# A Trainium2 transformer block: 336 instead of 352 dense columns in the expert products, and ScalarE makes some one-hot rows

## The chip, the cores and the metric

One core of a Trainium2 chip runs the whole block. The metric is device time in microseconds of one execution. TensorE multiplies matrices, VectorE and ScalarE do the elementwise work, GpSimd (POOL in the profile) issues gathers, SyncE (SP) issues the other copies. Each engine runs its own program in order, and semaphores order the engines among each other.

## The reference, cut to what matters

The first half is an attention mixer and is not touched. The second half is an expert layer with product keys: each of 512 tokens picks 128 of 16384 experts (8 heads, 16 each), with gate g.

```
def block(args):                       # xb tokens, ib chosen experts, gb gates
    ub = u[ib]
    h = jax.nn.gelu(jnp.einsum('ted,td->te', ub, xb), approximate=False)
    vb = v[ib]
    return jnp.einsum('te,ted->td', gb * h, vb)
```

## The kernel before, in words

Tokens lie in four blocks of 128. Blocks 0 to 2 (384 tokens) are done densely: every expert's u row is multiplied with every token, Gelu is taken, the result is multiplied by a gate matrix that is zero where a token did not choose the expert, and the product with v is added to acc. Block 3 is done by gathering the chosen rows (after the dense part has begun). The last PT = 32 tokens of block 2 have their u product from gathered rows as well, so the dense u products have UT = 384 - 32 = 352 columns; their v product stays dense, as their gates are multiplied by the Gelu before the gate matrix is built.

A product in full precision is three matmuls: each weight tile comes by DMA into `raw` (two buffers, 1 MB), ScalarE copies its high part to `wh` (`split_hi`), VectorE subtracts to get the low part `wl` (`lo(k)`, GpSimd in the first half of the kernel). TensorE then runs `gemm`: 16 chunks of three matmuls, 48 a unit (lines 392 to 394). SP loads tile k + 2 once `lo(k)` is done. ScalarE takes Gelu of unit k - 1 and then splits tile k + 1, so the hi part of the next unit is ready some 2.3 us after a unit starts, and its lo part some 4.5 us after.

- Units k = 0 to 67 (`N_PROUNITS`) are u units whose results go to `act_scratch`. Beside units 0 to 8 VectorE finishes the top-k and the lookups that turn positions into expert numbers (`lookup(t, c, half)`: two products and a sum over 1024 elements, four calls for a token block t). `LOOK_AT` and `TURN_AT` say at which unit other blocks are looked up and transposed (`turn_slots` on TensorE, `take_slots` on VectorE).
- The u product of the 32 tokens: 32 tokens x 128 experts lie as 4 x 32 partitions, so PN = 32 gathers of 128 rows of 8 KB. GpSimd issues gather j into one of two buffers (`pair_rows`, in acc, line 739) once dot j - 2 is done, and VectorE multiplies and sums it in `pair_dot(j)` (line 1370). `DOT_UNITS` lists the unit of each dot. Within a unit VectorE's order is written out: lo, one-hots of one gate batch, a lookup, the dots, one-hots of the second batch.
- Units 16 to 63 also build the gate matrix: 96 batches of four tokens, two in a unit. `hot(b)` writes on VectorE one one-hot for four tokens (line 1348) and four weighted one-hot rows `hot_gate` (line 1353: equal to the slot number, times the weight), and TensorE multiplies them after the third and the sixth part of eight of the unit (line 1830; the first batch follows 18 of the 48 matmuls). Unit k's VectorE work makes the batches of unit k + 1. ScalarE copies the results out (line 983), and SP stores 2 MB every fourth unit.
- The loop over 15 groups (`NMAIN`) has four u units and four v units (`chunk_unit`, 36 matmuls of 512 columns, lines 417 to 419) each. SP loads the gates of a group by `load_gates` (line 608) and the gathered tokens' gates by `load_pair_gates` (line 613), then goes on with the weights. VectorE multiplies them (`gate_mult`, line 1449). 17 groups follow in the tail with v units only; their u results were stored ahead.

## Time and profile before

| | |
|---|---|
| median of three runs | 3297.08 us (3296.84 to 3297.39) |
| profiled execution, its own time | 3297.4 us |
| its span, first to last instruction | 3295.7 us |
| mean granted TensorE clock | 0.997 |
| busy share PE, DVE, ACT, POOL | 99%, 69%, 33%, 27% |
| DMA, mean over the span | 231 GB/s |

The span is what the trace covers; 1.7 us lie around it. A matmul's recorded duration is longer than the distance to the next start, because they overlap. In a timeline, a bracket at the end of a line is idle time of that engine before it and what ended it.

### The profile page before, as it was taken

Reading aid. Unit: us, or ns where it says so; the run is one execution under the profiler, and the core shown is the slowest. Engines: PE = TensorE matmul, PEld = TensorE weight load, DVE = VectorE, ACT = ScalarE, POOL = GpSimd, SP = SyncE. Lnnn points to the kernel's source line nnn. Section 1 sums busy time; section 2 is a strip of 40 time slices with the busy share of each in tenths; the row PEclk is TensorE's granted clock in tenths of the full one; section 3 lists DMA queues with packets and bytes.
Section 4 is the critical chain, followed back from the end, with each engine's and each line's share of the span. In section 5 each row is a group of like instructions: output and inputs, shape, how many; then the busy total and the mean of one; then the engine's idle time right before and its main releaser. Section 6 shows DMA issues by size and latency. Waiting matters only on the chain.

```text
span 3295.7 us, 41701 instructions
## 1 busy us (share of the span) xinstructions
PE 3261.8 (99%) x16745; PEld 2869.3 (87%) x16745; DVE 2257.8 (69%) x2862; ACT 1075.8 (33%) x1095; POOL 904.4 (27%) x407
## 2 busy tenths in 40 slices
PE   7999999999999999999999999999999999999999
PEld 6778778887878899999999899989989998888887
DVE  4566541113027897887754888888888888888887
ACT  4232324444232233444443232322322323323221
POOL 4333333333433321010001323222323321223222
PEclk9999999999999999999999999999999999999999
DMA  3222222223223247787557989899988998899988
GB/s 144 86 77 80 85 77 77 77 77 141 98 110 124 89 153 270 258 289 266 225 192 260 344 324 347 330 338 336 349 323 327 345 348 303 328 330 343 339 323 316
DMA packets 178499, 761.97 MB, mean 231 GB/s; under 512 B 30048, under 2 KB 92512, under 8 KB 94048
## 3 DMA queue, kind: packets, MB, share of 16 engines
q1 hardware_dynamic: 136928, 458.67, 38.7%
q0 software_dynamic: 41472, 302.01, 24.7%
q8 instruction: 58, 0.95, 0.1%
q14 instruction: 41, 0.34, 0.0%
HBM read 714.82 MB, written 44.76 MB: 230 GB/s over the span
## 4 chain that ended last, share of the span: by engine, by line
PE 97%; DVE 1%; DMA 1%; ACT 0%; issue 0%; POOL 0%; SPq 0%; DVEq 0%; ACTq 0%
PE bank L392 18%; PE bank L394 18%; PE bank L393 18%; PE bank L417 12%; PE bank L418 12%; PE bank L419 12%; PE bank L1830 3%; PE bank L1685 1%; PE bank L1658 1%; PE bank L468 1%; PE bank L1719 1%; PE bank L1792 0%; PE bank L1732 0%; PE bank L1649 0%; DMA acc<-in_x 0%; DVE wl L1050 0%
## 5 line engine op out<-in xcount | busy, mean ns | idle before, releaser
L392 PE MATMUL bank<-xh,wh 128*128 128x352 f32 (+1 forms) x3184 | 1123.0, 353 | 3.8 <-DVE wl L1050 3.8
L394 PE MATMUL bank<-xh,wl 128*128 128x352 f32 (+1 forms) x3184 | 1104.6, 347 | 0.0
L393 PE MATMUL bank<-xl,wh 128*128 128x352 f32 (+1 forms) x3184 | 1103.8, 347 | 0.0
L372 ACT ACTIVATE wh<-raw 128x2048 fp32r<-128x2048 f32 x345 | 659.6, 1912 | 1016.4 <-PE bank L419 745.7
L1050 DVE TENSOR_TENSOR wl<-raw,wh 128x2048 fp32r<-128x2048 f32 x253 | 579.0, 2289 | 271.8 <-ACT wh L372 270.2
L392 PEld LDWEIGHTS bank<-xh,wh 128*128 128x128 f32 x3184 | 599.7, 188 | 48.7 <-DVE wl L1050 4.1
L393 PEld LDWEIGHTS bank<-xl,wh 128*128 128x128 f32 x3184 | 601.5, 189 | 44.7 <-issue 1.9
L394 PEld LDWEIGHTS bank<-xh,wl 128*128 128x128 f32 x3184 | 599.0, 188 | 45.0
L378 POOL TENSOR_TENSOR wl<-raw,wh 128x2048 fp32r<-128x2048 f32 x92 | 424.0, 4609 | 752.5 <-ACT wh L372 752.5
L752 POOL DMA_INDIRECT arena<-in_u_rows,g_idx x128 | 251.1, 1962 | 694.5 <-DVE acc L1485 238.6
L417 PE MATMUL bank<-wh,xh 128*128 128x512 f32 x1072 | 417.3, 389 | 1.0 <-DVE stat L1217 0.8
L418 PE MATMUL bank<-wl,xh 128*128 128x512 f32 x1072 | 417.0, 389 | 0.0
L419 PE MATMUL bank<-wh,xl 128*128 128x512 f32 x1072 | 417.0, 389 | 0.0
L752 POOL DMA_INDIRECT arena<-in_v_rows,g_idx x128 | 176.8, 1381 | 618.2 <-DVE acc L1485 315.8
L1464 DVE CUSTOM_DVE_ANT_0 arena<-arena 128x2048 f32<-128x2048 f32 x128 | 291.4, 2286 | 44.8 <-DMA arena<-in_u_rows,g_idx 44.7
L1485 DVE SCALAR_TENSOR_TENSOR acc<-arena,acc 128x2048 f32<-128x2048 f32 x128 | 300.3, 2346 | 5.6 <-DMA arena<-in_v_rows,g_idx 2.4
L417 PE MATMUL bank<-wh,gh 128*128 128x512 f32 x720 | 280.1, 389 | 0.0
L418 PE MATMUL bank<-wl,gh 128*128 128x512 f32 x720 | 280.1, 389 | 0.0
L419 PE MATMUL bank<-wh,gl 128*128 128x512 f32 x720 | 280.1, 389 | 0.0
L417 PEld LDWEIGHTS bank<-wh,xh 128*128 128x128 f32 x1072 | 201.3, 188 | 43.4 <-DVE stat L1217 1.0
L419 PEld LDWEIGHTS bank<-wh,xl 128*128 128x128 f32 x1072 | 201.3, 188 | 41.8
L418 PEld LDWEIGHTS bank<-wl,xh 128*128 128x128 f32 x1072 | 201.3, 188 | 41.5
(195 smaller groups left out, 2726.7 us busy)
## 6 DMA issues: line engine op xcount, KB each, us to landing
raw<-in_u SPq DMA_DIRECT2D x128, 1024.0 KB, 5.3
raw<-in_v SPq DMA_DIRECT2D x128, 1024.0 KB, 7.3
raw<-in_w_in SPq DMA_DIRECT2D x57, 1024.0 KB, 4.9
gate_scratch<-arena SPq DMA_DIRECT2D x12, 2048.0 KB, 7.3
arena<-gate_scratch SPq DMA_DIRECT2D x32, 704.0 KB, 9.0
raw<-in_w_out SPq DMA_DIRECT2D x16, 1024.0 KB, 4.9
raw<-in_w_pq SPq DMA_DIRECT2D x16, 1024.0 KB, 4.9
act_scratch<-arena SPq DMA_DIRECT2D x68, 176.0 KB, 5.0
```

The costliest lines, as they stand in the source:

```text
L372: nc.scalar.activation(wh[s][:], raw[s][:], ACT.Copy).then_inc(hi_done, 1)
L378: nc.gpsimd.tensor_tensor(wl[s][:], raw[s][:], wh[s][:].bitcast(F32), ALU.subtract).then_inc(lo_done, 1)
L392: nc.tensor.matmul(dst, w_h[:, c], xh[:, c, 0:width], start=(c == 0), stop=False)
L393: nc.tensor.matmul(dst, w_h[:, c], xl[:, c, 0:width], start=False, stop=False)
L394: last = nc.tensor.matmul(dst, w_l[:, c], xh[:, c, 0:width], start=False, stop=(c == KC - 1))
L417: nc.tensor.matmul(bank[:], a_hi(e)[:, rows_], w_h[:, e], start=begin, stop=False)
L418: nc.tensor.matmul(bank[:], a_hi(e)[:, rows_], w_l[:, e], start=False, stop=False)
L419: mm = nc.tensor.matmul(bank[:], a_lo(e)[:, rows_], w_h[:, e], start=False, stop=end)
L752: nc.gpsimd.indirect_dma_start(out=rows_g[n % ROW_BUFS], out_offset=None, in_=table, in_offset=bass.IndirectOffsetOnAxis(ap=g_idx[:, slot: ...
L1050: nc.vector.tensor_tensor(wl[k % 2][:], raw[k % 2][:], wh[k % 2][:].bitcast(F32), ALU.subtract).then_inc(lo_done, 1)
L1464: nc.vector.tensor_tensor_reduce(out=rows_g[b], in0=rows_g[b], in1=x_tok, scale=1.0, scalar=0.0, op0=ALU.mult, op1=ALU.add, accum_out=dots ...
L1485: nc.vector.scalar_tensor_tensor(out=acc[:, DB, :], in0=rows_g[b], scalar=dots[:, GM + j:GM + j + 1], in1=acc[:, DB, :], op0=ALU.mult, op1 ...
```

## The change

The dense u products get 336 columns. Sixteen more tokens (PB, the ones ahead of the 32) have their u product from gathered rows: NB = 16 further gathers and dots, with their x rows held in DRAM (`pair_dram`) and put into `pair_x` after the first 32 dots. Their indices and dot products change partitions by small copies on SP's queue. The dots have other units: two in each of units 12 to 15, 24 in 20 to 37, 16 in 40 to 51. The lookups of block 0 move to units 8 to 11, with a lo between the lookups of block 2. The weights of the last token block are transposed by themselves, late (`turn_pair`, `take_pair`). The gates of the 48 tokens are loaded in two copies. For every fourth of the first 84 batches, `rows_act(b)` makes the weighted rows on ScalarE as Relu(g - g |s - i|), eight instructions instead of VectorE's four. The new waits of the side copies, the definitions of semaphores and tiles, and the weights' and the indices' widened ranges are left out here.

```diff
 PT = 32
-UT = TD - PT
+PB = 16
+UT = TD - PT - PB
+FULL = UT // 32
...
-LOOK_AT = {1: GATE_FROM, 3: GATE_FROM + 29}
-TURN_AT = (9, GATE_FROM + 12, GATE_FROM + 28)
+LOOK_AT = {1: GATE_FROM, 3: GATE_FROM + 38}
+TURN_AT = (13, GATE_FROM + 12, GATE_FROM + 28)
+PAIR_TURN = GATE_FROM + 40
...
-DOT_UNITS = [8, 9, 10, 11, 12, 12, 13, 14, 15] + list(range(GATE_FROM + 4, GATE_FROM + 27))
-assert len(DOT_UNITS) == PN and UT % GT == 0
+ACT_ROWS = [_b for _b in range(0, (TD - PT - PB) // 4, 2 * GATE_STEP)]
+assert GATE_STEP == 2
+QB = P // PB
+NB = SLOTS // QB
+DOT_UNITS = sorted([12, 12, 13, 13, 14, 14, 15, 15] + list(range(20, 38)) + list(range(21, 38, 3)) +
+                   list(range(40, 52)) + list(range(42, 52, 3)))
...
+            sp.dma_start(pair_dram, rows[DB - 1][P - PT - PB:P - PT]).then_inc(side_stored, 16)
...
+                if k == 9:
+                    sp.wait_ge(all_chosen, 1)
+                    for q in range(QB):
+                        sp.dma_start(pb_idx[q * PB:(q + 1) * PB],
+                                     p_all[P - PT - PB:P - PT, q * NB:(q + 1) * NB]).then_inc(side_chosen, 16)
+                if k == DOT_UNITS[PN - 1] + 2:
                     sp.wait_ge(pair_used, PN)
+                    sp.wait_ge(side_stored, 16)
+                    for q in range(QB):
+                        sp.dma_start(pair_x[q * PB:(q + 1) * PB], pair_dram).then_inc(side_ready, 16)
+                if k == DOT_UNITS[-1] + 3:
+                    sp.wait_ge(pair_act, 2)
+                    sp.wait_ge(side_one, 1)
+                    for q in range(QB):
+                        sp.dma_start(p_h[P - PT - PB:P - PT, q * NB:(q + 1) * NB],
+                                     pb_dots[q * PB:(q + 1) * PB]).then_inc(side_back, 16)
+                if k == DOT_UNITS[-1] + 5:
+                    sp.wait_ge(pair_used, PN + NB)
                     sp.dma_start(acc[:, 0:DB, :], acc_dram).then_inc(acc_back, 16)
...
             def load_gates(group):
-                sp.dma_start(g_grp[:, 0:GRP * UT].rearrange("p (c n) -> p c n", c=UT // GT),
-                             gate_groups[group][:, 0:UT // GT]).then_inc(grp_loaded, 16)
+                sp.dma_start(g_grp[:, 0:GRP * GT * (FULL + 1)].rearrange("p (c n) -> p c n", c=FULL + 1),
+                             gate_groups[group][:, 0:FULL + 1]).then_inc(grp_loaded, 16)
             def load_pair_gates(group):
-                for c in range(UT // GT, NGC):
-                    sp.dma_start(h_grp.rearrange("p (e t) -> p e t", e=GRP)[:, :, c * GT:(c + 1) * GT],
-                                 pair_groups[group][:, c]).then_inc(pair_loaded, 16)
+                for c, begin in ((FULL, UT % GT), (FULL + 1, 0)):
+                    sp.dma_start(h_grp.rearrange("p (e t) -> p e t", e=GRP)[:, :, c * GT + begin:(c + 1) * GT],
+                                 pair_groups[group][:, c, :, begin:GT]).then_inc(pair_loaded, 16)
...
-            for j in range(PN):
+            for j in range(PN + NB):
                 if j >= 2:
                     pool.wait_ge(pair_used, j - 1)
+                if j == PN:
+                    pool.wait_ge(side_chosen, 16 * QB)
+                mine = p_idx[:, j:j + 1] if j < PN else pb_idx[:, j - PN:j - PN + 1]
                 nc.gpsimd.indirect_dma_start(
                     out=pair_rows[j % 2], out_offset=None, in_=u_rows,
-                    in_offset=bass.IndirectOffsetOnAxis(ap=p_idx[:, j:j + 1], axis=0)
+                    in_offset=bass.IndirectOffsetOnAxis(ap=mine, axis=0)
...
+            def rows_act(b):
+                mine = slotT[b // 32 % 2]
+                act.wait_ge(minus_done, b // 32 + 1)
+                act.wait_ge(gate_done, b + 1)
+                for n in range(4 * (b % 32), 4 * (b % 32) + 4):
+                    dst = hot_gate[b % 2][:, n % 4 * P:n % 4 * P + P]
+                    nc.scalar.activation(dst, iota128[:], ACT.Abs, bias=mine[:, 0, n:n + 1],
+                                         scale=-1.0).then_inc(diff_step, 1)
+                for n in range(4 * (b % 32), 4 * (b % 32) + 4):
+                    dst = hot_gate[b % 2][:, n % 4 * P:n % 4 * P + P]
+                    act.wait_ge(diff_step, 4 * ACT_ROWS.index(b) + n % 4 + 1)
+                    last = nc.scalar.activation(dst, dst, ACT.Relu, bias=mine[:, 2, n:n + 1],
+                                                scale=minus_g[:, n:n + 1])
+                last.then_inc(row_done, 1)
...
-                    act.wait_ge(pair_used, PN)
+                    act.wait_ge(pair_used, PN + NB)
                     nc.scalar.activation(p_dots, p_dots, ACT.Gelu).then_inc(pair_act, 1)
+                    nc.scalar.activation(pb_dots, pb_dots, ACT.Gelu).then_inc(pair_act, 1)
...
+                if GATE_STEP * (k + 1 - GATE_FROM) in ACT_ROWS:
+                    rows_act(GATE_STEP * (k + 1 - GATE_FROM))
...
+                if n0 == 0:
+                    t = b // 32
+                    if t:
+                        dve.wait_ge(row_done, len([a for a in ACT_ROWS if a < b]))
+                    nc.vector.tensor_scalar(minus_g, turned_slots[:, 2, :], -1.0, None,
+                                            ALU.mult).then_inc(minus_done, 1)
+                if b in ACT_ROWS:
+                    dve.wait_ge(minus_done, b // 32 + 1)
+                for n in range(n0, n0 + 4) if b not in ACT_ROWS else ():
...
+            def take_pair():
+                dve.wait_ge(slots_turned, DB + 1)
+                nc.vector.tensor_copy(slotT[(DB - 1) % 2][:, 2, P - PT - PB:P], banks[0][:, 3 * P - PT - PB:3 * P]
+                                      ).then_inc(slotT_done, 1)
+                dve.wait_ge(slotT_done, DB + 1)
             lo(N_PRO + 4)
             lookup(2, 0, 0)
             lo(N_PRO + 5)
             lookup(2, 0, 1)
+            lo(N_PRO + 6)
             lookup(2, 1, 0)
+            lo(N_PRO + 7)
             lookup(2, 1, 1)
             pair_index()
-            lo(N_PRO + 6)
-            lookup(0, 0, 0)
-            lookup(0, 0, 1)
-            lo(N_PRO + 7)
-            lookup(0, 1, 0)
             lo(N_PRO + 8)
-            lookup(0, 1, 1)
...
+                if k < 12:
+                    lookup(0, (k - 8) // 2, (k - 8) % 2)
...
+                if k == 20:
+                    dve.wait_ge(side_chosen, 16 * QB)
+                    nc.vector.memset(p_h[P // 2:P - PT], 1.0).then_inc(side_one, 1)
+                if k == DOT_UNITS[-1] + 3:
...
-                dve.wait_ge(pair_loaded, 16 * (NGC - UT // GT) * (g + 1))
+                dve.wait_ge(pair_loaded, 16 * 2 * (g + 1))
                 for j in range(GRP):
                     if 1 <= g <= NMAIN:
                         evacuated(dve, M_MAIN + GRP * (g - 1) + j)
                     mine = h_grp[:, j * TD:(j + 1) * TD].rearrange("p (c t) -> p c t", c=NGC)
-                    gates = g_grp.rearrange("p (c e t) -> p c e t", c=NGC, e=GRP)[:, 0:UT // GT, j, :]
-                    nc.vector.tensor_tensor(mine[:, 0:UT // GT], mine[:, 0:UT // GT], gates,
+                    gates = g_grp.rearrange("p (c e t) -> p c e t", c=NGC, e=GRP)[:, :, j, :]
+                    nc.vector.tensor_tensor(mine[:, FULL, 0:UT % GT], mine[:, FULL, 0:UT % GT],
+                                            gates[:, FULL, 0:UT % GT], ALU.mult)
+                    nc.vector.tensor_tensor(mine[:, 0:FULL], mine[:, 0:FULL], gates[:, 0:FULL],
...
+            def turn_pair():
+                pe.wait_ge(pair_done, 1)
+                pe.wait_ge(slotT_done, DB)
+                nc.tensor.transpose(banks[0][:, 2 * P:3 * P], best[:, DB - 1].rearrange("p h k -> p (h k)"),
+                                    ident[:]).then_inc(slots_turned, 1)
             def gate_batch(b, i):
                 pe.wait_ge(hot_done, i * (4 * GATE_STEP) + b + 1)
+                if b % 4 == 0:
+                    pe.wait_ge(row_done, i * GATE_STEP + b // 4 + 1)
...
```

## Rows read from the trace of the kernel before

**Rows 1.** The page, first part: busy us, share of the span, instructions.
```profile
PE 3261.8 (99%) x16745; PEld 2869.3 (87%) x16745; DVE 2257.8 (69%) x2862; ACT 1075.8 (33%) x1095; POOL 904.4 (27%) x407
```

**Rows 2.** Waits of TensorE: who for whom, us in total, times, longest.
```profile
PE bank L392 <- DVE wl L1050: 3.8, 1, 3.8
```

**Rows 3.** Timeline of ScalarE: start us, us, what. Gelus of u units.
```profile
1174.62 0.47 ACT L966 ACTIVATE arena<-bank 128x352 f32<-128x352 f32 x1 [5.83 <-PE bank L394]
...
1213.03 0.46 ACT L966 ACTIVATE arena<-bank 128x352 f32<-128x352 f32 x1 [5.41 <-PE bank L394]
...
1227.58 0.46 ACT L966 ACTIVATE arena<-bank 128x352 f32<-128x352 f32 x1 [12.29 <-PE bank L394]
```

**Rows 4.** The chain of work that ended last: start us, us, what.
```profile
1011.57 0.89 PE bank L1792 x8
1023.37 0.89 PE bank L1792 x8
...
1300.37 0.89 PE bank L1830 x8
...
1309.84 0.89 PE bank L1830 x8
```

**Rows 5.** Timeline of VectorE: first instruction of a lookup; lo(6).
```profile
1202.24 1.22 DVE L1325 TENSOR_TENSOR gl<-arena,iota 128x1024 fp32r<-128x1024 f32 x1
...
1214.42 2.29 DVE L1050 TENSOR_TENSOR wl<-raw,wh 128x2048 fp32r<-128x2048 f32 x1
```

**Rows 6.** Stretch 1218 to 1220: us, busy of each engine, PEclk, DMA share, GB/s.
```profile
1218.00:1220.00 2.00, 2.00 (x9) 2.00 (x8) 1.97 (x2) 0.00 (x0) 1.87 (x1) 0.50 0.63 213
```

**Rows 7.** Timeline of VectorE in unit 12 and after it.
```profile
1268.87 2.29 DVE L1050 TENSOR_TENSOR wl<-raw,wh 128x2048 fp32r<-128x2048 f32 x1 [3.23 <-ACT wh L372]
...
1273.29 2.29 DVE L1370 CUSTOM_DVE_ANT_0 acc<-acc 128x2048 f32<-128x2048 f32 x1
...
1280.81 2.29 DVE L1370 CUSTOM_DVE_ANT_0 acc<-acc 128x2048 f32<-128x2048 f32 x1 [1.91 <-DMA acc<-in_u_rows,arena]
...
1286.79 2.29 DVE L1370 CUSTOM_DVE_ANT_0 acc<-acc 128x2048 f32<-128x2048 f32 x1 [0.16 <-DMA acc<-in_u_rows,arena]
```

**Rows 8.** Timeline of GpSimd: a refill.
```profile
1273.64 2.75 POOL L739 DMA_INDIRECT acc<-in_u_rows,arena  x1 [6.80 <-DVE arena L1370]
```

**Rows 9.** Tile acc, 1210 to 1530: time of its 31 gathers.
```profile
DMA to landing us min/median/max: 5.8/6.2/10.1
```

**Rows 10.** Stretches: us, busy of each engine, PEclk, DMA share, GB/s.
```profile
1276.00:1292.00 16.00, 16.00 (x102) 16.00 (x101) 9.18 (x6) 5.07 (x5) 5.28 (x4) 1.00 0.94 347
...
2200.00:2400.00 200.00, 200.00 (x1050) 181.59 (x1050) 174.43 (x127) 57.63 (x53) 58.98 (x37) 1.00 0.93 345
```

**Rows 11.** Timeline of VectorE in a gate unit: one-hots of one batch.
```profile
1396.70 0.68 DVE L1348 TENSOR_TENSOR gh<-iota,arena 128x512 fp32r<-128x512 f32 x1
1397.30 1.11 DVE L1353 TENSOR_SCALAR arena<-iota,arena 128x128 f32<-128x128 f32 x4
```

**Rows 12.** Groups by shape, ScalarE: count, busy us, mean ns.
```profile
L983 ACT ACTIVATE arena<-bank 128x512 f32<-128x512 f32 x96 | 98.9, 1141 | 6.7 <-DMA gate_scratch<-arena 6.7
...
L809 ACT ACTIVATE arena<-bank,arena 128x128 f32<-128x128 f32 x8 | 2.9, 359 | 0.0
```

**Rows 13.** Line 613, the pair gate copy on SP: ns min/median/max, first and last.
```profile
L613 SPq DMA_DIRECT2D arena<-gate_scratch x32: 1104/2874/7679, 1770.1 to 3186.7; - x32
```

**Rows 14.** Timeline of SP: at the hand-over, and in a group of the loop.
```profile
1777.80 2.41 SPq L364 DMA_DIRECT2D raw<-in_u  x1
...
2051.07 1.82 SPq L613 DMA_DIRECT2D arena<-gate_scratch  x1
...
2057.64 0.34 SPq L364 DMA_DIRECT2D raw<-in_v  x1
```

**Rows 15.** Timeline of ScalarE at the hand-over.
```profile
1785.74 1.91 ACT L372 ACTIVATE wh<-raw 128x2048 fp32r<-128x2048 f32 x1 [1.96 <-DMA raw<-in_u]
...
1790.98 0.46 ACT L1013 ACTIVATE arena<-bank 128x352 f32<-128x352 f32 x1 [1.68 <-DVE gl L1456]
```

More of the change, by code:

```diff
@@ L69 @@
 PN = SLOTS // PQ
-DOT_UNITS = [8, 9, 10, 11, 12, 12, 13, 14, 15] + list(range(GATE_FROM + 4, GATE_FROM + 27))
-assert len(DOT_UNITS) == PN and UT % GT == 0
+ACT_ROWS = [_b for _b in range(0, (TD - PT - PB) // 4, 2 * GATE_STEP)]
[4 more added lines that the diff above has]
+                   list(range(40, 52)) + list(range(42, 52, 3)))
+assert len(DOT_UNITS) == PN + NB and DOT_UNITS[PN - 1] == 37 and DOT_UNITS[PN] == 40
+assert GATE_FROM == 16 and UT % 16 == 0 and FULL == UT // GT and PAIR_TURN < GATE_FROM + (SLOTS - PB - PT) // 4 + 32
 EPS = 1e-6
@@ L228, in build @@
         p_h = at(4992, SLOTS)
+        p_all = at(4992, SLOTS).bitcast(U32)
+        pb_idx = at(12432 - 2 * NB, NB).bitcast(U32)
+        pb_dots = at(12432 - NB, NB)
         look = gl[:, 0:1024]
+        minus_g = at(7040, P)
         gate_piece = at(0, NKEYS * GT)
@@ L320, in build @@
         hot_done = sem("hot_done")
+        minus_done = sem("minus_done")
+        diff_step = sem("diff_step")
+        row_done = sem("row_done")
         gate_done = sem("gate_done")
@@ L345, in build @@
         pair_done = sem("pair_done")
+        all_chosen = sem("all_chosen")
+        side_stored = sem("side_stored")
+        side_ready = sem("side_ready")
+        side_chosen = sem("side_chosen")
+        side_back = sem("side_back")
+        side_one = sem("side_one")
         gwt_done = sem("gwt_done")
@@ L1239, in _ @@
             dve.wait_ge(last_scaled, 1)
-            nc.vector.tensor_tensor(rows[DB - 1][P - PT:P], rows[DB - 1][P - PT:P], x_tok[P - PT:P],
+            nc.vector.tensor_tensor(rows[DB - 1][P // 2:P], rows[DB - 1][P // 2:P], x_tok[P // 2:P],
                                     ALU.mult).then_inc(pair_scaled, 1)
@@ L1347, in hot @@
                 dve.wait_ge(gate_done, b + 1)
-                nc.vector.tensor_tensor(
+                last = nc.vector.tensor_tensor(
                     gh[:, (b % 2) * 512:(b % 2) * 512 + 512].rearrange("p (t n) -> p t n", t=4),
@@ L1351, in hot @@
                     turned_slots[:, 1, n0:n0 + 4].unsqueeze(2).broadcast_to([P, 4, NKEYS]), ALU.is_equal)
-                for n in range(n0, n0 + 4):
+                if n0 == 0:
[7 more added lines that the diff above has]
+                for n in range(n0, n0 + 4) if b not in ACT_ROWS else ():
                     last = nc.vector.tensor_scalar(hot_gate[b % 2][:, (n - n0) * P:(n - n0 + 1) * P], iota128[:],
@@ L1355, in hot @@
                                                    ALU.is_equal, ALU.mult)
+                    if b % 4 == 0 and n == n0:
+                        last.then_inc(row_done, 1)
                 last.then_inc(hot_done, 1)
@@ L1431, in _ @@
                         take_slots(t)
+                if k == PAIR_TURN:
+                    take_pair()
                 if k == LOOK_AT[DB] + 4:
@@ L1855, in _ @@
             turn_slots(2)
-            with pe.Fori(turn_iters[1], GATE_UNITS // 4) as i:
+            with pe.Fori(turn_iters[1], (PAIR_TURN - GATE_FROM) // 4) as i:
+                gate_units(i)
+            turn_pair()
+            with pe.Fori((PAIR_TURN - GATE_FROM) // 4, GATE_UNITS // 4) as i:
                 gate_units(i)
```

23 lines of the change are left out of this document (15 added, 8 removed).

## Prediction, made before the changed kernel was seen or run

> **What bounds the kernel.** I read the page first: TensorE is busy for 3261.8 of 3295.7 us and no other engine passes 69% [rows 1]. Then the waits of TensorE alone. They are few; after the first norms there is one of any size, 3.8 us for a lo part from VectorE [rows 2]. So the time is the sum of TensorE's instructions, their clock, and the rare stalls. What another engine does counts only where TensorE comes to wait for it. The profiled run took 3297.4 us against a median of 3297.08, so the sum is made against 3297.4 and 0.3 us comes off at the end.
>
> **Narrower u products.** 128 u units (68 ahead of the dense loop, 60 in it) have 48 matmuls each, 6144 matmuls of width 352 in all. The pace comes from starts, since the durations overlap. At 352 columns five units lie between the Gelus at 1174.62 and 1213.03: 7.68 us a unit, 160.0 ns a matmul [rows 3]. At 512, a unit of 48 with one score block lies between 1011.57 and 1023.37: (11.80 - 0.89) / 48 = 227.3 ns [rows 4]. The slope is 67.3 / 160 = 0.42 ns a column, so 16 columns are worth 6.7 ns: 0.32 us a unit, **-41.4 us** over 6144. It counts in full only while TensorE waits for nobody. The lower bound of the gain is nothing, if a floor per matmul lay at 160 ns; two widths on one line with a fixed part of some 13 ns speak against it.
>
> **The reordered lookups.** Before, four lookup blocks of 3.77 us (three instructions of 1.22 to 1.23) run with one lo among them, and lo(6) ends at 1216.6 instead of before 1212.8 [rows 5]. TensorE waits 3.8 us [rows 2] and comes back at the lower clock, 1.2 GHz of 2.4: granted 0.50 in 1218 to 1220 [rows 6]. Gelu to Gelu is then 14.55 us instead of 7.68 [rows 3]: 6.9 us for the stall and its slow stretch together. The new order puts a lo between the lookups. Counted back from the Gelu at 1174.62 unit 0 starts at 1166.9; with units of 7.36 us unit 5 then starts at 1203.7 and unit 6 at 1211.1. The new lo(6) can start when its hi part is there, 2.3 us into unit 5, at 1206.0, after two lookups; it ends at 1208.3. lo(7) follows likewise to 1215.7, needed at 1218.4. The stall goes: **-6.9 us** (0 if another takes its place). lo(4), held by the end of the top-k, becomes ready about when the earlier unit 4 wants it, within some 0.1 us. The lookups of block 0 now fall in units 8 to 11, 2.2 + 3.8 us of VectorE work in 7.4, and hide.
>
> **The burst of dots.** This is where I expect a new stall. Units 12 to 15 now hold two dots each, eight in four units of 7.4 us, on two row buffers. Before, they held five. The trace has one unit with two, unit 12. Unit 7 starts with the Gelu at 1227.58 [rows 3], and five units and the transposes later (38.4 + 0.3) unit 12 does, at 1266.4. Its lo starts at 1268.87, the dots behind it each take 2.2, and the second, from 1273.29 [rows 7], ends 9 us into the unit; I write 8.9, as its hi part allows a lo 2.3 in. The first refill is issued at 1273.64 [rows 8]; the next dots start at 1280.81 and 1286.79, both held by their gather, although the u loads had the same pace. The second ends at 1289.0, 13.5 us after its predecessor [rows 7]. Landing takes 5.8 us at least, 6.2 at the median, 10.1 at most [rows 9]. A buffer cannot turn faster than dot 2.2 + issue 0.35 + landing. A pair with its u load and store is 3.3 MB; the stretch 1276 to 1292 moved 347 GB/s at 0.94 of the DMA engines [rows 10], which makes 9.5 us a pair. I take 13.5 for the first round and 9.8 for the two after it. From the start of unit 12, dot 1 ends at 8.9, dot 3 at 22.4, dot 5 at 32.2, dot 7 at 42.0.
>
> Queued behind these dots on VectorE are lo(15), lo(16) and the operands of gate batches 0 and 1. lo(15) ends at 24.6 where TensorE wants it at 22.4 (three units and the transposes of 0.3). lo(16) ends at 34.4. Batch 0 then needs the other one-hot (0.6), the negated weights (0.2) and, because batch 0 is one of ScalarE's, eight ScalarE instructions that wait for those weights (2.4, below): 45.2. Unstalled, TensorE reaches batch 0 at 29.7 + 2.9 = 32.6. The loss is 12.6 us of waiting plus a slow clock after the last wait, 6.9 - 3.8 = 3.1 from the stall of before: **+15.7 us**. Bounds: turns of 8.35 us with landings at the minimum and 2.0 for the rows give dot 7 at 34.0, batch 0 at 36.8, loss 4.2 with no clock loss; one gather per 6.0 us (1286.79 - 1280.81) after dot 3 and 2.9 for the rows give 46.4 and 50.1, loss 17.5 + 3.1 = 20.6. What is late next is the hi part of unit 17, since ScalarE sits in the wait for batch 0: 2.3 after 45.2, its lo 49.7, while unit 16 still has five eighths of its matmuls and two batches to do, to 51.6 or later. That hides.
>
> **The gate units.** The period is 9.47 us (1300.37 to 1309.84), two batches of 0.89 in it [rows 4]. After, 9.15. Over units 20 to 37 VectorE has lo 2.2, two one-hots 1.2, on average one and a half sets of weighted rows at 1.03, and 4/3 dots at 2.2 [rows 7, 11]: 7.9 us. A unit with two dots and no saved set has 9.9, its neighbours 6.4 to 7.7; a lo is done some 5 us ahead, which covers it. In units 16 to 19 the lookups make 8.7 of 9.15 where they filled 9.47 before. The 16 extra dots (35 us) and 16 gathers lie under the products here; the 21 batches given away take 21 x 1.03 = 22 us off VectorE. With that cover gone they would cost 13 us net. ScalarE pays 8 instructions for a batch. The nearest row, 128 x 128 with a bias read from memory, has 359 ns [rows 12]: 2.9 us at most; instructions of one engine overlap a little, so I take 2.4, and 2.0 as the least. Its Gelu (0.47), hi part (1.91) and two gate copies (1.14 each) end less than 4.7 us into the unit [rows 3, 12, 15], the rows by 7.1, and they are due 2.9 into the next, at 12.0: 4.9 us of cover, so it costs nothing. That holds the Abs and Relu even if each had to reload its table.
>
> The Trainium skill ("ScalarE: Activation LUTs", Table sets) says that relu, abs and copy are filler in every set, so no reload; the trace agrees for Copy, which runs between Gelus without a load, and no run shown here has Relu. Its rules for kernel authors would keep relu on VectorE: by our rows the batch is 1.03 us there and 2.4 here, which would speak against the move only if ScalarE were the bound.
>
> One late transpose with its wait: **+0.3 us**. The eight small index copies, the eight of x (128 KB each) and the eight of dots have two or more units until they are used, and queue on SP behind work of the same unit: 0. The restore of acc moves from iteration 44 to 56, again beside a gate store, with seven units left for it: 0.
>
> **Gates of the dense loop.** Each of the 32 groups now loads the gathered tokens' gates by two copies (32 and 64 KB) instead of one (64 KB), and VectorE has four more products of 16 columns (some 0.5 us a group; a group is 4 x 7.68 + 4 chunk units of 36 x 0.2273 = 63.4). SP issues the next load behind them, and a pair copy holds SP for 1.1, 2.9 (median) or 7.7 us [rows 13]. In the loop one ends at 2052.9 and the next load waits until 2057.6 for its lo anyway [rows 14]: 4.7 us of cover. At the hand-over there is little: the copy holds SP for 7.68 us, the u load follows at 1777.80, lands at 1785.7, its hi and lo parts take 4.2 and end at 1790.0, and TensorE wants it at 1790.9, the end of the unit before [rows 14, 15]. Another such copy, at 1.1 to 7.7 us, eats the 0.9 us: between 0 and 7, I take **+2.5**. For the tail and the loop together **+0.5**.
>
> The Trainium skill ("DMA: Bandwidth & Descriptors", Specifications) wants at least 512 bytes a piece; these have 64 and 128. Were each as dear as a 512-byte one, the group would move 0.26 MB more instead of 0.03, about 1% of its load, which changes the sum by nothing.
>
> **Sum.** -41.4 - 6.9 + 15.7 + 0.3 + 2.5 + 0.5 = -29.3 us; 3297.4 - 29.3 - 0.3 = 3267.8, say **3268 us**.
>
> **Rivals.**
> A. The burst costs little, since gathers overlap better than the one pair shows: loss 0 to 5, time 3252 to 3257. For it: the issue of the first refill alone took 2.75 us [rows 8], which need not come back. Against: two buffers and 3.3 MB per 7.4 us need 445 GB/s. 0.15.
> B. The dense loop doesn't give back its share. The DMA engines are at 0.93 there [rows 10], and loads, gathers and copies need the same time in fewer us. 60 units' gain (19.4 us) lost in half or in full: 3278 to 3287. For it: landings of up to 10 us [rows 9]; against: no TensorE wait there at all [rows 2]. 0.12.
> C. Slower. The second pair copy holds SP longer than its 4.7 us of cover and delays the next weight load. It decides once each of 32 groups loses 0.9 us at TensorE, that is once the copy takes over 5.6 us and the slack of the load itself is used as well; at 1 us a group the time is 3300, at 2 us 3332. For it: one pair copy did hold SP for 7.7 us; against: the median of 2.9 [rows 13]. 0.06.
> D. The change doesn't do what it says: a matmul of 336 costs what 352 does. Then 3309. 0.02.
> The likeliest, the forecast: 0.65, own range 3257 to 3276.
>
> The range takes in the forecast, most of A and the near part of B: 3252 to 3280. A difference under 0.2% (6.6 us) can't be told from none: faster is under 3290.5. Faster 0.91, same 0.03, slower 0.06.
>
> **What would show it.** Gelu to Gelu 7.36 us in units 1 to 5. No TensorE wait at 1212; instead waits for lo(15), lo(16) and the row semaphore of batch 0 between 1275 and 1305, with a granted clock near 0.5 behind them, and VectorE's dots waiting for gathers. Units of 9.15 us in the gate stretch, a group of 62.1 us in the loop. No table load at Abs or Relu. A small wait behind the second pair copy at the hand-over. The prediction is wrong if the dots' waits are short, or if the loop's groups keep 63.4 us.

## The result: 3281.4 us, half of the forecast gain

| | before | after | forecast |
|---|---|---|---|
| median of runs | 3296.96 us | 3281.38 us (3272.94 to 3284.86, six runs) | 3268 (3252 to 3280) |
| ratio | | 0.9951, 95% interval 0.9938 to 0.9965 | 0.9912 |
| profiled execution, own time / span | 3297.4 / 3295.7 | 3281.5 / 3279.8 | |
| mean granted clock | 0.997 | 0.996 | |

The sign was right, the size was not: -15.6 us instead of -29.3, and the median lies 1.4 us above the range. The profiled pair differs by 15.9 us, so it can be taken apart in its place. One of the six executions of the kernel before took 5539.25 us, which nothing here explains; the other five lie between 3295.84 and 3297.39. The first part of the page (busy us, share, instructions) answers to [rows 1]: TensorE is idle for 22.7 us more than before.

```profile
PE 3223.2 (98%) x16746; PEld 2826.2 (86%) x16746; DVE 2275.6 (69%) x2944; ACT 1133.9 (35%) x1264; POOL 950.4 (29%) x423
```

The waits of TensorE (us in total, times, longest) answer to [rows 2], where one line stood. Line 415 is a u unit, 440 a v unit of the loop and the tail, 1931 a gate batch.

```profile
PE bank L415 <- DVE wl L1112: 10.3, 3, 6.1
PE bank L440 <- DVE wl L1112: 8.1, 9, 2.4
PE bank L1931 <- ACT arena L1023: 8.0, 1, 8.0
```

**Width and lookups.** The timeline of ScalarE answers to [rows 3]: the Gelus at the starts of units 1, 6, 7, 12, 15, 16 and 17 (the one of unit 16 stands late, since ScalarE itself was held).

```profile
1172.91 0.45 ACT L1009 ACTIVATE arena<-bank 128x336 f32<-128x336 f32 x1 [5.52 <-PE bank L417]
...
1209.71 0.45 ACT L1009 ACTIVATE arena<-bank 128x336 f32<-128x336 f32 x1 [5.10 <-PE bank L417]
...
1217.07 0.45 ACT L1009 ACTIVATE arena<-bank 128x336 f32<-128x336 f32 x1 [5.11 <-PE bank L417]
...
1253.87 0.45 ACT L1009 ACTIVATE arena<-bank 128x336 f32<-128x336 f32 x1 [5.10 <-PE bank L417]
...
1276.29 0.45 ACT L1009 ACTIVATE arena<-bank 128x336 f32<-128x336 f32 x1 [5.11 <-PE bank L417]
...
1304.50 0.43 ACT L1009 ACTIVATE arena<-bank 128x336 f32<-128x336 f32 x1
...
1313.70 0.45 ACT L1009 ACTIVATE arena<-bank 128x336 f32<-128x336 f32 x1 [6.98 <-PE bank L417]
```

1172.91 to 1209.71 is five units of 7.36 us, the forecast pace, and the next one is 7.36 as well: the stall of unit 6 is gone. Up to 1276.29 nothing is lost. From the start of unit 12 at 1253.87 to unit 17 there are five units, the transposes and two batches: 36.8 + 0.3 + 1.8 would end at 1292.8; unit 17 starts at 1313.7. **The burst cost 20.9 us** where 15.7 were forecast.

**Inside the burst.** First VectorE: the second dot of each of units 12 to 15, and the lo parts of units 15 and 16 behind them (answers to [rows 7]); then GpSimd's issues of the gathers (to [rows 8]), and the time from issue to landing of the eight gathers in the window 1255 to 1303 (to [rows 9]).

```profile
1260.65 2.29 DVE L1449 CUSTOM_DVE_ANT_0 acc<-acc 128x2048 f32<-128x2048 f32 x1
...
1273.24 2.29 DVE L1449 CUSTOM_DVE_ANT_0 acc<-acc 128x2048 f32<-128x2048 f32 x1 [2.58 <-DMA acc<-in_u_rows,arena]
...
1275.45 2.29 DVE L1112 TENSOR_TENSOR wl<-raw,wh 128x2048 fp32r<-128x2048 f32 x1
...
1286.91 2.29 DVE L1449 CUSTOM_DVE_ANT_0 acc<-acc 128x2048 f32<-128x2048 f32 x1 [6.96 <-DMA acc<-in_u_rows,arena]
...
1289.13 2.28 DVE L1112 TENSOR_TENSOR wl<-raw,wh 128x2048 fp32r<-128x2048 f32 x1
...
1298.70 2.29 DVE L1449 CUSTOM_DVE_ANT_0 acc<-acc 128x2048 f32<-128x2048 f32 x1 [5.08 <-DMA acc<-in_u_rows,arena]
```

```profile
1261.00 2.74 POOL L782 DMA_INDIRECT acc<-in_u_rows,arena  x1 [36.83 <-DVE arena L1449]
1264.05 2.57 POOL L782 DMA_INDIRECT acc<-in_u_rows,arena  x1 [0.30 <-issue]
1270.92 0.94 POOL L782 DMA_INDIRECT acc<-in_u_rows,arena  x1 [4.30 <-DVE arena L1449]
1275.81 2.75 POOL L782 DMA_INDIRECT acc<-in_u_rows,arena  x1 [3.95 <-DVE arena L1449]
1280.22 0.94 POOL L782 DMA_INDIRECT acc<-in_u_rows,arena  x1 [1.67 <-DVE arena L1449]
1289.48 2.75 POOL L782 DMA_INDIRECT acc<-in_u_rows,arena  x1 [8.32 <-DVE arena L1449]
```

```profile
DMA to landing us min/median/max: 5.4/8.2/11.1
```

The second dots are 12.6, 13.7 and 11.8 us apart (forecast 13.5, 9.8, 9.8), and the last ends 47.1 us into unit 12 (forecast 42.0). Each interval is a chain: dot, some 0.3 us until the next issue begins, issue, transfer. The middle one: the dot ends at 1275.5, the issue starts at 1275.81 and takes 2.75, the rows are there at 1286.91, 8.35 later. The last one: dot 2.3, pause 0.3, issue 2.75, transfer 6.5. The landing times above, like those of [rows 9], count from the start of the issue, so these two gathers took 11.1 and 9.2 us. Read GpSimd beside VectorE: an issue takes 0.94 us where VectorE is idle (1270.92, 1280.22), and where VectorE is in a lo part or a dot it ends 0.8 us after that instruction does (1275.81 + 2.75 = 1278.56; the lo ended at 1277.74). Stretches of the burst (us, busy of each engine, PEclk, DMA share, GB/s) show what that does to the transfers.

```profile
1276.00:1279.00 3.00, 1.46 (x10) 1.21 (x9) 3.00 (x2) 2.25 (x2) 2.56 (x1) 1.00 0.11 19
1283.00:1287.00 4.00, 2.43 (x16) 2.15 (x15) 0.09 (x1) 0.00 (x0) 0.00 (x0) 1.00 1.03 426
1287.00:1291.00 4.00, 0.00 (x0) 0.00 (x0) 4.00 (x3) 0.00 (x0) 1.52 (x1) 0.79 0.12 51
1291.00:1295.00 4.00, 3.45 (x12) 3.46 (x13) 2.62 (x3) 0.00 (x0) 2.16 (x2) 0.50 0.65 207
1295.00:1299.00 4.00, 1.63 (x7) 1.35 (x6) 0.30 (x1) 0.00 (x0) 0.00 (x0) 0.86 1.01 426
...
1303.00:1307.00 4.00, 2.35 (x10) 2.36 (x11) 0.73 (x3) 3.73 (x7) 0.00 (x0) 0.50 0.90 302
```

The DMA engines stand nearly idle, then run full: 19 GB/s, 426, 51, 207, 426. The forecast had spread 3.3 MB evenly over a round at 347 GB/s [rows 10]. TensorE waits 1.5 us for lo(15), up to 1277.80, and the granted clock stays at 1.00. It waits twice more (timeline of TensorE), 6.1 and 8.0 us, and these two waits are followed by matmuls at the lower clock, 1.2 of 2.4 GHz: 0.50 from 1291 to 1295, and 0.50 again from 1303 to 1307.

```profile
1291.55 0.64 PE L415 MATMUL bank<-xh,wh 128*128 128x336 f32 x1 [6.12 <-DVE wl L1112]
...
1304.64 1.65 PE L1931 MATMUL bank<-arena,gh 128*128 128x128 f32 x6 [8.02 <-ACT arena L1023]
```

The burst is 15.7 us of waiting (forecast 12.6) and some 5.2 of slow clock and the like (forecast 3.1). ScalarE's rows of batch 0, four Abs and four Relu, stand in its timeline without a table load, 2.8 us for the eight; the 23.2 us ahead of them are ScalarE's wait for the negated weights, queued on VectorE behind the dots.

```profile
1301.78 1.28 ACT L1018 ACTIVATE arena<-iota,arena 128x128 f32<-128x128 f32 x4 [23.24 <-DVE arena L1419]
1302.96 1.63 ACT L1023 ACTIVATE arena<-arena 128x128 f32<-128x128 f32 x4
```

**Gate units, hand-over, loop, tail.** Gate units take 9.17 us (forecast 9.15), TensorE without a wait. At the hand-over the hi part waits for the u load, as forecast (ScalarE, to [rows 15]); the last Gelu of the 68 units and the first of the loop are 10.4 us apart instead of 7.4, **3.0 us** for 2.5. The pair copies on SP (ns min/median/max) are twice as many as in [rows 13] and each about as long at the median; at the hand-over the two hold SP for 11.7 us where one held it for 7.7.

```profile
1780.96 1.92 ACT L395 ACTIVATE wh<-raw 128x2048 fp32r<-128x2048 f32 x1 [5.07 <-DMA raw<-in_u]
```

```profile
L653 SPq DMA_DIRECT2D arena<-gate_scratch x64: 405/2589/8363, 1762.7 to 3176.9; - x64
```

From the first Gelu of the loop to its last it took 913.1 us before and takes 900.1: 13.0 us gained where the width was to bring 19.4, with seven waits of TensorE for lo parts of v tiles, 7.3 us in all. The trace of before holds more than the forecast read: a u unit of the loop took 7.73 us there (Gelus at 2045.14 and 2052.87) and not 7.68, a group 63.57 and not 63.4. With u units of 7.36 us, groups of 62.11 us and no wait the loop takes 891.5 (experiment 6), 21.6 us less, so 8.6 us are lost in it. The tail, from there to the last add into acc, grew from 571.8 to 574.1.

The profiled pair by stages: ahead of unit 1 -1.7; units -6.2, which is -21.6 of width, -6.9 of the old stall, +20.9 of the burst, +0.3, and 1.1 left over, of which 1.0 are 48 gate units at 9.17 for 9.15; hand-over +2.7; loop -13.0; tail +2.3; together -15.9. The first of these is mostly chance: in thirteen other profiles of kernels that are the same up to there the first Gelu stands between 1173.0 and 1174.9, here at 1172.91.

### The profile page after: what moved, and what is told of

It reads as the page before. It is cut to its first block and busy times, and to the rows that moved or that the text cites. A ratio compares the mean times of both kernels' runs of the same rounds, so it can differ in the third digit from the quotient of the medians.

```text
span 3279.8 us, 42128 instructions
## 1 busy us (share of the span) xinstructions
PE 3223.2 (98%) x16746; PEld 2826.2 (86%) x16746; DVE 2275.6 (69%) x2944; ACT 1133.9 (35%) x1264; POOL 950.4 (29%) x423
## 5 line engine op out<-in xcount | busy, mean ns | idle before, releaser
L415 PE MATMUL bank<-xh,wh 128*128 128x336 f32 (+1 forms) x3184 | 1106.6, 348 | 10.3 <-DVE wl L1112 10.3
L417 PE MATMUL bank<-xh,wl 128*128 128x336 f32 (+1 forms) x3184 | 1090.9, 343 | 0.0
L416 PE MATMUL bank<-xl,wh 128*128 128x336 f32 (+1 forms) x3184 | 1088.9, 342 | 0.0
L795 POOL DMA_INDIRECT arena<-in_v_rows,g_idx x128 | 189.9, 1483 | 597.3 <-DVE acc L1579 298.7
```

Of the source, the lines that this page charges most:

```text
L415: nc.tensor.matmul(dst, w_h[:, c], xh[:, c, 0:width], start=(c == 0), stop=False)
L416: nc.tensor.matmul(dst, w_h[:, c], xl[:, c, 0:width], start=False, stop=False)
L417: last = nc.tensor.matmul(dst, w_l[:, c], xh[:, c, 0:width], start=False, stop=(c == KC - 1))
L795: nc.gpsimd.indirect_dma_start(out=rows_g[n % ROW_BUFS], out_offset=None, in_=table, in_offset=bass.IndirectOffsetOnAxis(ap=g_idx[:, slot: ...
```

## The experiments

Ratios are to the kernel before, with 95% intervals. Loop is first to last Gelu of the dense loop in the profiled execution, 913.1 us before and 900.1 after.

**1. Width alone: the kernel before, its u products 336 wide.** Sixteen columns of the u product stay out.

```diff
-                gemm(pe, N_PRO + k, M_PRO + k, width=UT)
+                gemm(pe, N_PRO + k, M_PRO + k, width=UT - 16)
```

> The kernel before with its u matmuls cut to 336 columns and nothing else changed (the 16 columns behind them are not computed anew). Theory 1, the width is worth its full price and the loop has room in its copies: 6144 x 6.7 ns = 41 us less, 3256, a few 0.1 us of TensorE waits in the loop. Theory 2, the loop's stretch of four u units is bound by its transfers as soon as a unit takes 7.36 us: TensorE waits for lo parts in the loop as in the changed kernel (7 to 9 waits, 8 us lost), 3262 to 3266. If a matmul had a floor: 3297.

3264.54 us (3258.91 to 3271.51), 0.9906 [0.9890, 0.9921]. -32 of the 41 us. The profiled run, the fastest (-38.5), keeps the stall of unit 6, which grew from 3.8 to 5.3 us since VectorE's lookups don't shrink with the width; its loop took 893.0. So the width pays what was counted in the profiled run, the median is 6 us short of it, and already this kernel's runs spread over 12.6 us where the kernel before, run beside it, spreads over 6.8. The median lies in the range of the second theory, the profile near the first.

**2. The reordered lookups alone**, in the kernel before (352 columns, transposes at unit 11). It isn't quite the order of the change: two of block 0's four lookups move, to units 8 and 9.

> The kernel before, at 352 columns, with only the lookups and their lo parts reordered (a lo behind each lookup, two lookups moved to units 8 and 9, the transposes to unit 11). If the wait of 3.8 us with its slow clock was worth 6.9 us and nothing takes its place: 3290. If the later indices make another wait: 3297.

3295.42 (3293.86 to 3296.32), 0.9995 [0.9987, 1.0004]: no change. The wait at 1212 is gone, but an equal one has come. Gelus of this run:

```profile
1275.30 0.46 ACT L966 ACTIVATE arena<-bank 128x352 f32<-128x352 f32 x1 [5.42 <-PE bank L394]
...
1288.62 0.47 ACT L966 ACTIVATE arena<-bank 128x352 f32<-128x352 f32 x1 [11.05 <-PE bank L394]
```

Without the first stall TensorE reaches unit 14 before the lo part that is queued behind the two dots of unit 12. The stall had been hiding that. **Then the same kernel with the second dot of unit 12 moved to unit 30:**

```diff
-DOT_UNITS = [8, 9, 10, 11, 12, 12, 13, 14, 15] + list(range(GATE_FROM + 4, GATE_FROM + 27))
+DOT_UNITS = [8, 9, 10, 11, 12, 13, 14, 15] + sorted(list(range(GATE_FROM + 4, GATE_FROM + 27)) + [30])
```

> The kernel before with the lookups reordered and unit 12's second dot moved to unit 30. With the lookups alone a wait of 3.8 us went and one of 3.8 us came two units behind the pair of dots. If that pair is what makes it, no TensorE wait is left in units 0 to 16 and the time is 3290. If VectorE's queue is late whatever the pair: 3295 again.

3290.28 (3289.43 to 3293.01), 0.9982 [0.9973, 0.9991], -6.1 us: the term of -6.9 is real, once no double dot stands behind it.

**3. The dots spread.** The changed kernel with two dots in unit 12 and one each in 13 to 15; the 27 others lie in units 20 to 37.

```diff
-DOT_UNITS = sorted([12, 12, 13, 13, 14, 14, 15, 15] + list(range(20, 38)) + list(range(21, 38, 3)) +
+DOT_UNITS = [12, 12, 13, 14, 15, 20, 21, 21, 22, 23, 23, 24, 25, 25, 26, 27, 27, 28, 29, 29, 30, 31,
```

> The changed kernel with five dots in units 12 to 15 (two, one, one, one) and 27 in units 20 to 37. If the burst of eight dots costs what its three waits and slow clocks show (22 us), they go and the time is 3259 to 3262. If gathers then run short in units 20 to 37, where 1.5 dots a unit need 5.9 us a gather, new VectorE waits appear there and part is lost: 3262 to 3270. If the burst is not the cause: 3281.

3265.89 (3257.95 to 3275.16), 0.9907 [0.9892, 0.9921]: 15.5 us better than the changed kernel. In the profile the burst's waits went from 15.7 to 0.4 us and the units' part from 602.5 to 585.6, by 16.9: the burst's 20.9 less waits elsewhere in the units. What the dots in units 12 to 15 cost is thereby shown. The median lies in the expectation's second range (gathers short in units 20 to 37), the profiled run, 3257.95, in neither: it has 2.5 us of waits for rows in the gate units, and what the slower runs lose was not profiled.

**4. Batch 0's weighted rows on VectorE; then all rows there.** Changed kernel; the count of finished row sets follows the list.

```diff
-ACT_ROWS = [_b for _b in range(0, (TD - PT - PB) // 4, 2 * GATE_STEP)]
+ACT_ROWS = [_b for _b in range(4, (TD - PT - PB) // 4, 2 * GATE_STEP)]
```

> The changed kernel with the rows of batch 0 made by VectorE. TensorE waits for VectorE instead of ScalarE at batch 0, 2.7 us of ScalarE rows become 1.0 us, and ScalarE is free to take the Gelu and the hi part of the next unit during the wait. 2 to 3 us less than 3281, the slow clock behind the wait stays. If the wait at batch 0 were for ScalarE's own work and not for the dots, 8 us less.

3280.38, 0.9944 [0.9930, 0.9958]: no clear difference, where 2 to 3 us were expected. The wait of TensorE is 7.9 us for VectorE's line 1424 instead of 8.0 for ScalarE's 1023. Both stand behind the same dots.

> The changed kernel with all weighted rows on VectorE again. If VectorE has room in the gate units as the sum said (about one us a pair of units more): only batch 0 changes, 1 to 3 us less than 3281, as ScalarE no longer stands in a wait there. If VectorE is short in the gate units with the dots, TensorE waits for its one-hots between 1320 and 1750 appear and the time is 5 us or more over 3281.

With an empty list: 3278.06 (3276.13 to 3281.66), 0.9947 [0.9934, 0.9960]; units' part 601.7 for 602.5. With a third of the dots bunched ahead of the gate stage, ScalarE's rows bring nothing; VectorE has room for all of them.

**5. Gate copies.** Without the second pair copy (16 tokens' gates are then not loaded):

```diff
-                for c, begin in ((FULL, UT % GT), (FULL + 1, 0)):
+                for c, begin in ((FULL + 1, 0),):
```

> The changed kernel without the second copy of gates in each group (the gates of 16 tokens are not loaded). If the second copy and its 512 small pieces make the loop's weight loads late (the slower rival), the loop's and the tail's TensorE waits go and some 8 to 11 us come back: 3271 to 3274, and the wait at the hand-over falls from 2.6 us to 1 or less. If the faster units alone are the cause, the time stays within 3 us of 3281.

3278.50 (3276.01 to 3282.63), 0.9942 [0.9928, 0.9955]. The wait at the hand-over went from 2.6 to 0.7 us. The loop took 897.6 with 4.2 us of waits left in it, and the tail has 3.8 us of waits. The copy is worth 3 us by the medians, some two of them at the hand-over: rival C's second copy alone is not what took the loop's gain.

**The gate copies two units later**, behind more of the v loads:

```diff
-                    if k == 2:
+                    if k == 4:
```

> The changed kernel with each group's gate copies in the loop issued two weight loads later, behind the third v load instead of ahead of the second. If the loop's waits come from weight loads queued behind gate copies on SP and in the DMA engines, they go: 5 to 9 us less than 3281, and the spread of the runs narrows. If the stretch of four u units lacks bandwidth whatever the order, the waits stay: within 3 us of 3281. If the gates then come too late, TensorE waits at the first v unit of groups: more than 3281.

3277.82, 0.9947 [0.9935, 0.9960], in two bands: 3271.3, 3271.4, 3273.0 and 3282.7, 3283.5, 3283.7. The profiled run was of the lower band, with no wait in the loop (891.5). A second profiled execution of the same kernel:

> The kernel with the later gate copies once more, for a second profile. Its six runs stood in two bands, three at 3271 to 3273 and three at 3283 to 3284, and the profile was of the low one. A profile of the high one would show where 12 us go: by one theory TensorE waits in the loop or the tail for lo parts behind late v loads, by the other longer waits in the burst.

3282.97, loop 902.0 with 6.6 us of waits. So this run of the upper band has a loop 10 us longer. The same edit on the kernel of experiment 1:

> The kernel before with u matmuls of 336 columns (16 columns not computed anew) and the gate copies of a group of the loop two weight loads later. If the order on SP is what the faster u units lose in the loop: 2 to 6 us below 3264.5, and a narrower spread than 12.6 us. If not: 3264.

3258.94 (3257.16 to 3263.63), 0.9886 [0.9871, 0.9901], loop 891.6 and 5.6 us better than experiment 1. The order helps, but does not settle it.

**6. Transfers.** The changed kernel, with the loop's gathers of block 3 fetching an eighth of each row (all but the first three; what they feed is left out).

```diff
+                cut = D // 8 if ROW_BUFS <= n < 2 * GROUP_SLOTS[NMAIN].start else D
...
-                    out=rows_g[n % ROW_BUFS], out_offset=None, in_=table,
+                    out=rows_g[n % ROW_BUFS][:, 0:cut], out_offset=None, in_=table if cut == D else part_rows[table is v_rows],
```

> The changed kernel, but the gathers of block 3 in the dense loop fetch an eighth of each row, all but the first three (what they multiply is left out of the result). They are 37 of the transfers in a 200 us stretch of the loop, more bytes than the weights. If the loop's late v loads come from the transfers as a whole (DMA share 0.93 or more), the loop from first to last Gelu takes 891 to 893 in every run, the spread of the runs falls to 2 us or less, and the median is 3270 to 3274. If the cause is SyncE held by the two gate copies ahead of the next load, whatever the other transfers do, the loop keeps 900 and the median stays at 3279 to 3283.

3271.74 (3270.54 to 3280.83), 0.9931 [0.9915, 0.9948]: 9.6 us below the changed kernel by the medians, 6.6 by the ratios, whose intervals overlap, with its burst in place (17.2 us of waits) and every copy of SP issued where it was. The loop takes 891.5 us. Stretches of 900 us in the loop, the changed kernel first, then this one:

```profile
1800.00:2700.00 900.00, 892.65 (x4812) 808.66 (x4811) 783.84 (x606) 267.00 (x244) 293.28 (x168) 1.00 0.92 342
```

```profile
1800.00:2700.00 900.00, 900.00 (x4860) 817.47 (x4859) 795.85 (x621) 268.60 (x249) 303.40 (x169) 1.00 0.52 173
```

Half the bytes, the same instructions (169 of GpSimd for 168), and TensorE never idle. What the eighth took away stands on VectorE: its waits for gathered u rows of block 3 between 1800 and 2700, first before, then changed. This run has none.

```profile
DVE arena L1464 <- DMA arena<-in_u_rows,g_idx: 40.7, 28, 3.0
```

```profile
DVE arena L1558 <- DMA arena<-in_u_rows,g_idx: 55.0, 27, 4.8
```

The longest of the changed kernel's seven waits in the loop, on ScalarE, VectorE (twice) and TensorE: hi part, dot, lo part, first matmul of the first v unit.

```profile
2550.98 1.91 ACT L395 ACTIVATE wh<-raw 128x2048 fp32r<-128x2048 f32 x1
```

```profile
2555.73 2.29 DVE L1558 CUSTOM_DVE_ANT_0 arena<-arena 128x2048 f32<-128x2048 f32 x1 [4.82 <-DMA arena<-in_u_rows,g_idx]
...
2557.95 2.29 DVE L1112 TENSOR_TENSOR wl<-raw,wh 128x2048 fp32r<-128x2048 f32 x1
```

```profile
2560.37 0.49 PE L440 MATMUL bank<-wh,gh 128*128 128x512 f32 x1 [2.41 <-DVE wl L1112]
```

The v tile and its hi part were there in time, done at 2552.9. The lo part stood behind a dot of block 3 that waited 4.8 us for its gathered rows. All seven waits are of this form: the dot waited 3.0 to 4.8 us, and the hi part was done 2.9 to 5.1 us before the lo part began. It is the burst once more, in small: the next operand queued behind a dot whose rows are late.

Why the rows are late is not settled. From issue to landing such a gather took 9.3 us at the median before, 9.9 in the changed kernel, 7.8 with the later gate copies (experiment 5), 4.6 here. Both fewer bytes and copies out of the way help. The edit does not separate the two, since with fewer bytes a gate copy holds SP for less as well, 2.6 us at most in the loop for 5.6. Rival B had the transfers of the loop right, at somewhat under its lower size, and neither it nor C had named the gathered rows. What did not follow: one of the four runs is still 9 us above the others, where a spread of 2 us was expected. One of the changed kernel's own six runs (3272.94) was about as short, against three of four here, so the size rests mostly on the profiled loops.

**7. All of it.** Spread dots, batch 0's rows on VectorE, gate copies later, and at the hand-over the u load ahead of the pair copies.

> The changed kernel with five dots in units 12 to 15 and 27 in 20 to 37, batch 0 on VectorE, the gate copies of a group behind the third v load, and at the hand-over the u load ahead of the gathered tokens' gate copies. Sum of the causes: 22 for the burst, 8 for the loop, 2.6 for the hand-over off 3281 give 3249 to 3254. If the loop lacks bandwidth whatever the order: 3257 to 3264, as with the spread dots alone.

3258.70 (3253.81 to 3266.90), **0.9895 [0.9880, 0.9909]**, the best kernel that computes everything: 22.7 us under the changed one. A second profiled execution:

> The kernel with all four repairs once more, for a second profile. At 3254 again it has no TensorE wait in loop and tail; at 3259 to 3267 the waits of this profile show where the spread arises.

3263.29, loop 903.6 against 891.7 in the first. ScalarE's waits for v tiles in the two profiles:

```profile
ACT wh L394 <- DMA raw<-in_v: 25.9, 3, 10.1
```

```profile
ACT wh L394 <- DMA raw<-in_v: 89.0, 10, 10.4
```

The same program, and the v tiles come late ten times or three times. With the later copies the long loop has another form than in experiment 6: in four of its five waits of TensorE (7.5 us in all) VectorE had first stood 2.0 to 4.0 us ahead of the gate products, and the hi part 9.3 to 10.4 us in its wait for the v tile. With the loop's gathers at half the bytes, then at an eighth (what they feed is left out in both):

> The kernel with all four repairs whose gathers in the loop bring half rows (4 KB instead of 8 KB, so the output of the gathered token block is not the reference's); dots and additions stay. If the spread of the runs and the late v loads come from a lack of transfer rate in the loop (340 GB/s asked): every run near 3252, the loop's TensorE waits gone, a spread under 4 us. If they come from the order on SP or from VectorE: 3254 to 3267 as before.

> The kernel with the spread dots, row batch 0 on VectorE, the late gate copies and the reordered hand-over, and here the gathers of block 3 in the dense loop fetch an eighth of each row, all but the first three (what they multiply is left out of the result). If transfers as a whole cause the spread of its runs (3254 to 3267): 3252 to 3256 in every run, the loop 891. If something else that varies from run to run causes it, the runs still differ by 8 us or more.

3255.36 (3249.85 to 3260.08), 0.9879 [0.9865, 0.9894], and 3255.88 (3252.02 to 3259.13), 0.9879 [0.9863, 0.9895]. The loops took 891.7 and 891.5 with ScalarE waiting once for a v tile. The spread, of four runs each, falls from 13 us to 10 and 7, not to the 4 us expected if full transfers were the only cause.

**Its rows all back on VectorE:**

> The kernel with all four repairs and all weighted rows on VectorE. With the dots spread VectorE has lo 2.2, one-hots 1.2, rows 2.1 and 1.5 dots 3.3 = 8.8 us of 9.15 in units 20 to 37. If the ScalarE rows are needed there, TensorE waits for one-hots and the time is 5 us or more over 3259; if they are worth nothing, 3256 to 3262.

3277.72 (3261.93 to 3282.02), 0.9926 [0.9907, 0.9946]. That is 19 us more by the medians, and 25 between the profiled runs, which tell what is due to the rows: the units' part is 593.3 us against 585.1, with 6.8 us of TensorE waiting for VectorE's rows. Another 17.5 us are in the loop (909.2), where no row is made; two of the six runs (3262 and 3263) are as short as if they lacked them. So ScalarE's rows are worth 8 us once the dots lie in the gate stage, and nothing where they are bunched ahead of it (experiment 4).

**The tail's copies behind the next v load:**

```diff
+                    load_tail(SET_START[q] + i + 2)
...
-                    load_tail(SET_START[q] + i + 2)
```

> The kernel with all four repairs, and in the tail as well each group's copies issued behind the next v load. If the spread of the runs (3254 to 3267) comes from weight loads that queue behind these copies in the tail: 3252 to 3256 with a spread of a few us. If it comes from elsewhere: median near 3259 with the same spread.

3298.94, 1.0002 [0.9990, 1.0014], a miss: TensorE waits 20.6 us in the tail, which takes 607.5. There the gates are needed sooner than the tile: VectorE stands 55.9 us, eight times, in waits for gate copies, with the lo parts queued behind.

## Why the prediction was wrong, by its steps

**Width, -41.4: right.** 7.36 us a unit to the hundredth, and experiment 1's fastest run gained 38.5 while keeping a larger stall. 352 was on no floor. In the loop the step was too low by 2.2 us, since the u unit of before was taken at 7.68 and was 7.73 there.

**Lookups, -6.9: right** as a term (-6.1 in experiment 2), and it needed care that the text did not give: alone it brings nothing, since unit 12's double dot steps in ("0 if another takes its place" was its bound).

**The burst, +15.7: a step that failed, by 5.2 us.** Mechanism, place and order of the waits (lo(15), lo(16), batch 0) came as written. The size of the later rounds did not: 13.7 and 11.8 us for 9.8. The term that was mis-sized is the landing. A round of 9.8 us leaves 7.25 for it, beside the dot (2.2) and the 0.35 between a dot's end and the next issue's start; it took 11.1 and 9.2. The forecast had spread the bytes evenly over a round, at 347 GB/s. In the trace the transfers of a round stand nearly still while its issue takes 2.75 us. The prediction had that issue in [rows 8] before it and called it one that need not come back; in the burst it comes back in every round, whenever a dot has a lo or a second dot right behind it. The slow clock was counted after the last wait alone, though both long waits have it. The 20.9 us measured lie 0.3 above the upper bound of the step.

**Gate units, 0: right.** 9.17 us a unit, no wait; no table load, the rows 2.8 us for the forecast 2.4, hidden. The Trainium skill ("ScalarE: Activation LUTs", Table sets) has relu and abs in every table set, and the trace agrees: no load stands at lines 1018 and 1023.

**Hand-over, +2.5: right** (3.0).

**Loop and tail, +0.5: the step that failed by most, 8.2 us.** Of the 19.4 us of width the profiled loop gave 13.0, and the tail cost 2.3: the term is 8.7. The price was taken from SP's cover for one copy. What the trace shows in its place is VectorE: seven lo parts queued behind a dot whose gathered rows were late (experiment 6). The "no TensorE wait there at all" of [rows 2] was read as slack. VectorE already stood in that wait 28 times before, up to 3.0 us, and each group of 63.57 us now has 62.11 for the same bytes, at a DMA share of 0.93 [rows 10]. Rival B named the transfers with 0.12, at half or all of 19.4 lost; 6.4 of it was, and 8.6 of the 21.6 that the trace holds. The measured time lies in its range only because the larger burst came on top.

Put right, the sum reads -41.4 - 6.9 + 20.9 + 0.3 + 3.0 + 8.7 = -15.4, against -15.9 of the profiled pair and -15.6 of the medians.

**Open.** Why the loop of one and the same kernel takes 891.5 us in one execution and 902.0 in another (experiment 5), or 891.7 and 903.6 (experiment 7), while the sets of 7 to 17 runs of the kernel before stay within 2.1 to 7.3 us. Fewer bytes or later gate copies seem to make the long form rarer, on four to six runs each, but the totals still spread over 7 to 10 us with an eighth of the gathers, in executions that were not profiled. Also open is whether the slow issues alone, with even transfers, would make the burst as long; no run separates the two.

## What to carry to other kernels

Work given to a queue that holds the next operands costs by the chain of its slowest round trip (issue, landing, use), not by bytes over a mean rate: count each link from the longest row seen, and count a slow clock after every long wait. A bound engine with no waits may still have little slack: look at how long its suppliers wait for their transfers, and at what stands behind them in their queue, before saying that the same bytes fit in less time. Trace a late operand instruction by instruction: here the tile that the lo part is made of was in time, the work ahead of it on VectorE was not. And removing one stall moves the next due time forward, so the neighbour that it covered has to be priced with it.

## What the runs showed of the hardware

An indirect gather's issue on GpSimd takes 0.94 us beside an idle VectorE and 2.57 to 2.75 when it meets a lo part or a dot, ending 0.8 us after that instruction in all four slow issues of the burst (the first two lie at 1261.00 and 1264.05). The Trainium skill ("GPSIMD Engine Reference", Specifications) says that the two share their SBUF interfaces, with contention when a VectorE instruction has two SBUF inputs, as a lo part (`raw`, `wh`) and a dot have; the trace agrees, at some 1.8 us a time. A wait of 1.5 us, and one of 2.4 us in the loop, left TensorE's granted clock at 1.00; waits of 6.1 and 8.0 us were followed by 0.50. The DMA engines moved 426 GB/s over stretches of 4 us, nearly a quarter above the 342 to 347 of the loop.
